# Short convolution: first tap on ScalarE from the bank, low parts of xc on GpSimd

### What does this kernel compute?

```python
u = h @ w_in                                   # (512, 1024) @ (1024, 4096)
x_m, z, glu_a, glu_b = split(u)
x_c = silu(causal_depthwise_conv(x_m, w_conv_m, b_conv_m))      # 4 taps
q = einsum("bthd,hde->bthe", heads(x_c), w_q)  # 4 heads of 256
k = einsum("bthd,hde->bthe", heads(x_c), w_k)
v = einsum("bthd,hde->bthe", heads(x_m), w_v)
...
a = causal_depthwise_conv(glu_a * sigmoid(glu_b), w_dw, b_dw)   # 31 taps
```

### Which lines change?

ScalarE, which copies each x_m bank twice (rounded and in float32), reads it a third time with the tap's weight as scale and so writes the last tap's product, with which the sum starts. The bank is held until that read. VectorE adds the other three taps. The low part of xc is subtracted by GpSimd, in its own program beside x_m and z, and no longer by VectorE.

```diff
@@ TensorE
                     gemm(f"x_m{l}{half}", 0, DT, h, lambda n: ("x_m", l, 4 * half + n),
-                         lambda n: (xm_f, (l, 4 * half + n)))
+                         lambda n: (conv4_first, (l, 4 * half + n)))
@@ ScalarE, x_m(n)
                     act.e.activation(x_f[r][:, :], ps[:, :], ACT.Copy).then_inc(xm_f.mark(l, n), 1)
+                    if n >= 4:
+                        act.wait_ge(*xc_ready.at(l, n - 4))
+                    w = p[:, W_CONV_M + 8 * (CONV_M - 1) + n:W_CONV_M + 8 * (CONV_M - 1) + n + 1]
+                    act.e.activation(acc4[j][:, :], ps[:, :], ACT.Copy, scale=w).then_inc(conv4_first.mark(l, n), 1)
@@ VectorE
                 def x_m(n):
                     dve.wait_ge(*xm_f.at(l, n))
-                    if n >= 4:
-                        dve.wait_ge(*xc_ready.at(l, n - 4))
-                    for k in range(CONV_M - 1, -1, -1):
+                    dve.wait_ge(*conv4_first.at(l, n))
+                    for k in range(CONV_M - 2, -1, -1):
                         back = CONV_M - 1 - k
-                        if back == 0:
-                            m = dve.e.tensor_scalar(acc, xf, w, None, ALU.mult)
-                        else:
+                        if back > 1:
                             dve.wait_ge(*conv4.at(l, n, k + 1))
-                            m = dve.e.scalar_tensor_tensor(acc[:, back:], xf[:, 0:T - back], w, acc[:, back:], ALU.mult,
-                                                           ALU.add)
-                        m.then_inc(conv4.mark(l, n, k), 1)
-                    waiting.append(n)
-                def xc_low(keep):
...
-                        dve.e.tensor_tensor(lo[:, :], acc4[n % 4][:, :], hi[:, :].bitcast(F32), ALU.subtract).then_inc(
-                            xc_ready.mark(l, n), 1)
+                        dve.e.scalar_tensor_tensor(acc[:, back:], xf[:, 0:T - back], w, acc[:, back:], ALU.mult,
+                                                   ALU.add).then_inc(conv4.mark(l, n, k), 1)
                 def beside_x(kh):
                     taps.run(3 - 2 * kh)
-                    xc_low(1)
                 def beside_z(kh):
                     taps.run(4)
-                    xc_low(0)
@@ GpSimd
+                waiting = []
+                def xc_low(keep):
+                    while len(waiting) > keep:
+                        n = waiting.pop(0)
+                        hi, lo = xc[n % 4]
+                        pool.wait_ge(*xc_hi_ready.at(l, n))
+                        pool.e.tensor_tensor(lo[:, :], acc4[n % 4][:, :], hi[:, :].bitcast(F32), ALU.subtract).then_inc(
+                            xc_ready.mark(l, n), 1)
+                def beside_z():
+                    taps.run(1)
+                    xc_low(0)
                 def x_m(n):
...
                         xm_lo_ready.mark(l, n), 1)
+                    waiting.append(n)
                 for half in range(2):
-                    gemm(f"x_m{l}{half}", 0, DT, lambda n: x_m(4 * half + n))
-                    gemm(f"z{l}{half}", 0, DT, None, lambda: taps.run(1))
+                    gemm(f"x_m{l}{half}", 0, DT, lambda n: x_m(4 * half + n), lambda: xc_low(1))
+                    gemm(f"z{l}{half}", 0, DT, None, beside_z)
```

More of the change, by code:

```diff
@@ L365, in build @@
         xm_hi_ready, xm_f, xm_lo_ready = signal("xm_hi_ready"), signal("xm_f"), signal("xm_lo_ready")
+        conv4_first = signal("conv4_first_tap")
         conv4, xc_act, xc_hi_ready, xc_ready = (signal(n) for n in ("conv4_tap", "xc_silu", "xc_hi_ready", "xc_ready"))
@@ L1857, in layer @@
                     taps.limit = (124, len(VECTOR_TAPS))[half]
-                waiting = []
                 def x_m(n):
```

### What does the profiler show before the change?

How to read it: one execution, slowest core, us unless ns; L and a number is a source line. 1 busy time by engine, 2 the same in 40 slices (tenths; PEclk the granted TensorE clock), 3 DMA queues, 4 the chain that set the end, 5 groups by cost and what they waited for, 6 DMA issues and landing times.

```text
span 2708.1 us, 28532 instructions
## 1 busy us (share of the span) xinstructions
PE 2370.8 (88%) x10893; PEld 1844.6 (68%) x10893; DVE 1358.8 (50%) x2320; ACT 985.5 (36%) x1607; POOL 1095.2 (40%) x596
## 2 busy tenths in 40 slices
PE   5988768879999899958888898996997888999997
PEld 2767536657888677744666777784787666888886
DVE  4899963676556339995316543314221473203322
ACT  2325545333323333536534232324222464422223
POOL 1436623534444435652353243453341331444443
PEclk8999989989999999978998999997999898999998
DMA  6522201635565232220132343332211111233331
GB/s 209 189 90 86 67 8 31 202 104 176 188 192 189 85 110 82 78 74 0 32 109 94 111 133 125 114 102 93 63 53 53 42 46 34 94 125 102 91 104 47
DMA packets 157976, 265.71 MB, mean 98 GB/s; under 512 B 27792, under 2 KB 35472, under 8 KB 157840
## 3 DMA queue, kind: packets, MB, share of 16 engines
q1 hardware_dynamic: 149488, 249.53, 29.5%
q10 hardware_dynamic: 8352, 14.35, 1.6%
HBM read 255.46 MB, written 8.39 MB: 97 GB/s over the span
## 4 chain that ended last, share of the span: by engine, by line
PE 69%; DVE 19%; ACT 5%; POOL 2%; issue 2%; DMA 2%; SPq 0%; DVEq 0%; ACTq 0%
PE bank L613 20%; PE bank L614 20%; PE bank L615 20%; DVE bank L1842 7%; DVE acc L1872 2%; DVE gemv_acc L1679 1%; POOL w_lo L2232 1%; DMA w_raw<-in_w_ada 1%; DVE y L1746 1%; PE bank L720 1%; PE bank L909 1%; DVE acc L1869 1%; PE bank L739 1%; DVE x_all L1740 1%; PE bank L895 1%
## 5 line engine op out<-in xcount | busy, mean ns | idle before, releaser
L2232 POOL TENSOR_TENSOR w_lo<-w_raw,w_hi 128x1024 fp32r<-128x1024 f32 x344 | 819.7, 2405 | 1050.5 <-ACT w_hi L1090 1049.9
L613 PE MATMUL bank<-h_hi,w_lo 128*128 128x512 f32 x1728 | 701.7, 406 | 102.6 <-POOL w_lo L2232 48.1
L614 PE MATMUL bank<-h_lo,w_hi 128*128 128x512 f32 x1728 | 687.5, 398 | 0.0
L615 PE MATMUL bank<-h_hi,w_hi 128*128 128x512 f32 x1728 | 686.5, 397 | 0.0
L1090 ACT ACTIVATE w_hi<-w_raw 128x1024 fp32r<-128x1024 f32 x344 | 343.8, 1041 | 879.4 <-PE bank L615 666.3
L613 PEld LDWEIGHTS bank<-h_hi,w_lo 128*128 128x128 f32 x1728 | 333.2, 193 | 199.2 <-issue 112.4
L615 PEld LDWEIGHTS bank<-h_hi,w_hi 128*128 128x128 f32 x1728 | 333.2, 193 | 72.2
L614 PEld LDWEIGHTS bank<-h_lo,w_hi 128*128 128x128 f32 x1728 | 333.9, 193 | 69.1 <-issue 3.1
L1842 DVE SCALAR_TENSOR_TENSOR bank<-a_pad,params,bank 128x512 f32<-128x512 f32 x406 | 276.5, 748 | 2.1
L613 PE MATMUL bank<-f_hi,w_lo 128*128 128x512 f32 x512 | 203.3, 397 | 4.3 <-DVE f_lo L1960 1.9
L615 PE MATMUL bank<-f_hi,w_hi 128*128 128x512 f32 x512 | 201.7, 394 | 0.0
(11 more groups left out here) (296 smaller groups left out, 3400.4 us busy)
## 6 DMA issues: line engine op xcount, KB each, us to landing
w_raw<-in_w_in SPq DMA_DIRECT2D x144, 512.0 KB, 3.7
w_raw<-in_w_ff SPq DMA_DIRECT2D x128, 512.0 KB, 4.1
w_raw<-in_w_ada SPq DMA_DIRECT2D x96, 512.0 KB, 4.5
w_raw<-in_w_out SPq DMA_DIRECT2D x32, 512.0 KB, 3.7
w_raw<-in_w_mod SPq DMA_DIRECT2D x24, 512.0 KB, 5.7
x_spill<-x_all ACTq DMA_DIRECT2D x3, 2048.0 KB, 8.2
x_old<-x_spill ACTq DMA_DIRECT2D x2, 2048.0 KB, 11.0
w_raw<-in_w_out_attn SPq DMA_DIRECT2D x8, 512.0 KB, 3.6
```

Source lines behind the costliest of these rows:

```text
L613: pe.e.matmul(ps, w_lo[t][:, c0:c0 + P], hi, start=first, stop=False, skip_group_check=True)
L614: pe.e.matmul(ps, w_hi[t][:, c0:c0 + P], lo, start=False, stop=False, skip_group_check=True)
L615: return pe.e.matmul(ps, w_hi[t][:, c0:c0 + P], hi, start=False, stop=last, skip_group_check=True)
L2232: pool.e.tensor_tensor(w_lo[t][:, place], raw[s][:, 0:size], w_hi[t][:, place].bitcast(F32), ALU.subtract).then_inc(raw_free[s], 1)
```

### How fast was the old version?

| | |
|---|---|
| time, median of 3 | 2704.48 us (2702.7 to 2711.1) |
| profiled execution, its own time | 2709.37 us |
| its span | 2708.1 us |
| busy share of the span | PE 88%, DVE 50%, POOL 40%, ACT 36% |
| chain that ended last, by engine | PE 69%, DVE 19%, ACT 5%, POOL 2% |
| 180 to 340 us (layer 0, x_m to the last taps), busy | DVE 33.87, 36.78, 36.81, 37.21 of each 40 us |
| the same slices, busy | POOL 17.85, 28.99, 24.51, 26.29; ACT 16.03, 20.28, 20.54, 21.17 of each 40 us |
| 1058 to 1198 us (layer 1, the same stage), PE's waits in total | 7.8 us in 2 for DVE's v, 6.3 us in 2 for POOL's w_lo |

### Did it help?

About level: a run takes 0.4% less time than it did.

With the change the kernel takes 2698.72 us (median of 16 runs, 2690.21 to 2703.81), against 2707.50 us for the kernel before (16 runs, 2702.70 to 2717.05). The ratio is 0.996, with a 95% interval of 0.995 to 0.997. The profiled execution took 2699.03 us, its span is 2697.7 us.

What follows compares the result with a forecast made beforehand. The prediction took TensorE's stops for VectorE and GpSimd, 7.1 us a half, as the ceiling. It expected 4 us back in each of four halves: 2704.5 - 16 = 2688 us, range 2673 to 2702.

Steps and rivals of the forecast that it cites:

- VectorE's saved time is not the gain: Where each layer projects x_m and z and multiplies q, k, v: 21.6 us of VectorE work leaving each layer is not the gain.
- only TensorE's stops could come back: In the four halves, the ceiling is TensorE's waits for VectorE's v copy and GpSimd's low weights, some 28 us in all.
- GpSimd's low weights would hold TensorE nearly as long as VectorE's v had: At TensorE's 3.9 us stop for v: VectorE released it at 240.48, GpSimd's low weights had finished only at 239.45.
- the fourth chain would move forward by 4 us a half, and TensorE with it,: VectorE's fourth convolution chain, before SiLU and GpSimd's weights: earlier by 4 us a half (2 to 6), TensorE likewise; sum 16 us.
- at most 8.4 us from the chain: VectorE's fourth convolution chain sheds four taps of 1.48 us and two low parts of 1.25 us, 8.4 us at most.
- The rival forecast: GpSimd's two low parts before the next weights lengthen TensorE's stop by 2 x 1.59 us; about 13 us, 2717 us; slower 0.08.
- The ceiling of 7.1 us a half: TensorE's stops in each half, 3.9 us for VectorE's v and 3.2 us for GpSimd's low weights, cap the gain.

### Why the gain was smaller than forecast

**Cause.** The ratio was 0.996. The kernel took 2698.7 us, where 2688 us was forecast: 8.8 us were gained and not 16, inside the stated range. The kernel is faster because ScalarE writes the first tap: that part alone measured 0.9923, and the low parts moved alone 0.9999. The change acts in four halves, two in each layer, each with four tiles of x_m, z, and the q, k, v of two heads. In one trace of each kernel the four halves together became 12.7 us shorter with the full change, 13.7 us with the first tap alone and 0.4 us with the low parts alone. So the low parts' move added nothing. By the ratios it took away about half of the first tap's gain, but of that the halves show only 1.0 us.

What limits the full change is that VectorE's three remaining taps read both inputs from SBUF and are stretched while GpSimd subtracts. Their mean rose from 1096 to 1631 ns. For 48 taps that is 25.7 us, taken back from the 43.3 us that left VectorE. With the full change and the taps reading x_m from its PSUM bank, each took 748 ns, the halves were 36.8 us shorter than before, and the kernel took 2668.2 us, ratio 0.9844.

**That VectorE's saved time is not the gain** was right for the 43.3 us of moved instructions, as the halves became 12.7 us shorter. The reason given, that only TensorE's stops could come back, did not hold. Most of that time came back on VectorE itself, in the longer taps: in the halves it was busy 242.4 us before and 225.7 us after, 16.7 us less. With the taps reading PSUM and the low parts on VectorE, it was busy 43.3 us less in the halves, and they were 42.3 us shorter. With the low parts on GpSimd as well, 58 us less on VectorE made them 36.8 us shorter, so VectorE's time is not the only limit either.

**That GpSimd's low weights would hold TensorE nearly as long as VectorE's v had** was right. The stop went from 3.9 us for v to 2.9 us for the weights of the half's second head, in three halves of four (1.3 us in the other). The chain of waits of the kernel after shows the path to that stop (layer 0: start us, us, what):

```profile
210.49 2.16 DVE acc L1873
212.68 2.72 DVE acc L1873
215.42 1.67 DVE acc L1873
217.11 0.73 ACT acc L1293
218.57 1.29 POOL xc_lo L2283
219.86 1.27 POOL conv_acc L2267
...
239.06 1.28 POOL w_lo L2221
240.43 0.77 PE bank L614
```

It is the path that was named, from VectorE's fourth convolution chain (the taps of the half's fourth tile of x_m) through SiLU to GpSimd's weights; a low part and GpSimd's taps lie between.

**That the fourth chain would move forward by 4 us a half, and TensorE with it,** is the step that was mis-sized. Counted from ScalarE's first read of x_m, it ended at 24.7 and 25.6 us in layer 0's halves before and ends at 23.4 in both after: 1.3 and 2.2 us. The forecast took at most 8.4 us from the chain, at the means of four first taps and two low parts, 1.48 and 1.25 us, and left the taps behind them as they were. But the first tap's 1.48 us was mostly waiting: in the kernel before it took 477 ns at the least and 2557 at the most. Where GpSimd was busy, the wait passed on to the next instruction. The timeline of the kernel before shows the place:

```profile
208.41 5.59 POOL L2232 TENSOR_TENSOR w_lo<-w_raw,w_hi 128x1024 fp32r<-128x1024 f32 x2
...
209.58 2.23 DVE L1882 TENSOR_TENSOR xc_lo<-acc,xc_hi 128x512 fp32r<-128x512 f32 x1
211.73 2.56 DVE L1869 TENSOR_SCALAR acc<-x_m_f,params 128x512 f32<-128x512 f32 x1
214.32 2.32 DVE L1872 SCALAR_TENSOR_TENSOR acc<-x_m_f,params,acc 128x511 f32<-128x511 f32 x3
```

Beside 5.6 us of weight subtractions, a low part took 2.23 us and a first tap 2.56, and the three taps after it ran free at 2.32 us. After the change, the same 5.6 us of GpSimd and a low part of xc behind it met the three taps, which took 6.7 us. Before, everything from the low part to the end of the chain had taken 7.1 us.

The halves became shorter by more than the chain moved, 3.2 us each on average. Of the 12.7 us, 7.2 us are the same matmuls, busy 230.6 us before and 223.4 us after, at granted clocks of 0.94 to 0.98 where they had been 0.89 to 0.95. The forecast had no term for this. By an estimate from these numbers the time would have been some 2706 us without it, above the forecast's range of 2673 to 2702 us. That the time fell into the range was in part luck.

**The rival forecast, that two low parts in GpSimd's order would lengthen TensorE's stop for low weights by 3.2 us,** showed at a quarter of that size. With the low parts moved alone, the stop for z's weights rose from 3.2 to 4.0 us; in the full change it fell to 2.3 us, and with the first tap moved alone to 1.1 us: the first tap's relief outweighed it.

**The ceiling of 7.1 us a half, taken from TensorE's stops,** was too low. With the taps fed from PSUM, layer 0's two halves took 113.5 us and not 131.4, 9.0 us less for each. Here the stops cost more than their own length: in the first half the granted clock was 0.93 with the three stops and 1.00 with one of 2.3 us left, and the same matmuls were busy 4.4 us less, 60.1 and not 64.5 us.

The Trainium skill, "SBUF — State Buffer", section "Who interferes with whom", says that a VectorE instruction with two SBUF inputs contends with a GpSimd instruction that reads SBUF, and one with at most one SBUF input, outside the two-port modes, does not. The runs agree: 1631 against 748 ns for the same taps.

Open: what the low parts' move costs in the full change, and by which way. The first tap alone has a ratio of 0.9923 against 0.996, yet its halves are only 1.0 us shorter. With the taps reading PSUM, the low parts on GpSimd or on VectorE gave 0.9844 or 0.9837, the same within the intervals, yet the halves were 5.5 us shorter with them on VectorE. How much comes from stretched taps and how much from their place in GpSimd's order is not separated.

### What carries over to other kernels?

Compare the mean duration of a VectorE instruction with the minimum of the same shape. Here the mean of the first tap, 1480 ns against 477, held a wait inside the instruction, and taking the instruction away handed the wait to the next one; such an instruction is better costed at its minimum. Before moving elementwise work from VectorE to GpSimd, look at what VectorE will then run beside it: with two inputs in SBUF the two engines slowed each other here, and moving 19.6 us of low parts alone gained nothing. A third choice was worth more here than either placement: leave one operand in PSUM.

### What was not expected of the hardware?

A stretched tap waits for a GpSimd instruction to end. In the full change, each of the 40 taps that took more than 0.9 us ended 0.54 or 0.55 us after the end of a GpSimd subtraction, whatever its own length.

The collision costs both engines. With the taps reading PSUM, GpSimd's low parts of x_m took 1300 ns where the full change had 1738, and a pair of weight subtractions 4.77 us where it had 5.60. A first tap as tensor_scalar, which has only one tensor input in SBUF, was stretched too, from 477 ns to as much as 2557 ns.
